# A mixer and MoE trunk: GpSimd's low parts of weights in four operations, its adaLN products in two

**Profile.** The page is one execution under the profiler, slowest core; times in us unless marked ns, Lnnn a source line. Parts: engine busy times, 40 slices in busy tenths (PEclk is TensorE's granted clock), DMA queues, the critical chain, the costliest instruction groups (busy, mean ns, idle before and its releaser), DMA issues.

```text
span 1846.2 us, 23028 instructions
## 1 busy us (share of the span) xinstructions
PE 1617.7 (88%) x8880; PEld 1360.8 (74%) x8880; DVE 1081.1 (59%) x1794; ACT 741.0 (40%) x1035; POOL 790.2 (43%) x291
## 2 busy tenths in 40 slices
PE   5799987899999989999659999879989988999992
PEld 5687775668777768888548877666877776888881
DVE  5426548555666664777451444766465565487774
ACT  1333244533323242767333323552333224356660
POOL 2334444255464534444234434315436353435442
PEclk9999998899999998999869999889999999999996
DMA  8245354245644237899442232222332312779994
GB/s 286 69 137 168 97 151 146 83 133 159 188 148 149 69 108 269 309 382 382 166 164 92 87 111 80 91 72 81 114 126 80 107 66 91 283 271 381 383 366 164
DMA packets 249210, 314.23 MB, mean 170 GB/s; under 512 B 8448, under 2 KB 196480, under 8 KB 249088
## 3 DMA queue, kind: packets, MB, share of 16 engines
q1 hardware_dynamic: 231568, 255.38, 42.0%
q10 hardware_dynamic: 12368, 38.35, 5.4%
q0 software_dynamic: 5152, 18.88, 2.8%
HBM read 268.54 MB, written 44.04 MB: 169 GB/s over the span
## 4 chain that ended last, share of the span: by engine, by line
PE 54%; DVE 22%; DMA 6%; POOL 6%; ACT 6%; issue 5%; ACTq 1%; SPq 1%; DVEq 0%; POOLq 0%
PE pj L454 13%; PE pj L455 13%; PE pj L456 13%; PE ov L625 4%; DVE hT_lo L1690 4%; ACT hT_hi L926 3%; POOL w_lo L1855 3%; PE tr L617 2%; DMA raw<-in_w_in 2%; POOL merged L1883 2%; DVE val L1761 2%; DVE aux L1502 2%; DVE hT_lo L1714 1%; PE sc L609 1%; DVE w_lo L1690 1%
## 5 line engine op out<-in xcount | busy, mean ns | idle before, releaser
L454 PE MATMUL pj<-w_hi,hT_hi 128*128 128x256 f32 (+3 forms) x1744 | 618.7, 355 | 20.8 <-POOL w_lo L1855 14.6
L1855 POOL TENSOR_TENSOR w_lo<-raw,w_hi 128x2048 fp32r<-128x2048 f32 (+2 forms) x85 | 391.5, 4606 | 552.3 <-ACT w_hi L926 552.2
L455 PE MATMUL pj<-w_lo,hT_hi 128*128 128x256 f32 (+3 forms) x1744 | 597.2, 342 | 0.0
L456 PE MATMUL pj<-w_hi,hT_lo 128*128 128x256 f32 (+3 forms) x1744 | 596.8, 342 | 0.0
L454 PEld LDWEIGHTS pj<-w_hi,hT_hi 128*128 128x128 f32 x1744 | 337.8, 194 | 78.1 <-POOL w_lo L1855 20.6
L456 PEld LDWEIGHTS pj<-w_hi,hT_lo 128*128 128x128 f32 x1744 | 336.0, 193 | 37.3
L455 PEld LDWEIGHTS pj<-w_lo,hT_hi 128*128 128x128 f32 x1744 | 337.0, 193 | 32.3 <-issue 0.5
L926 ACT ACTIVATE w_hi<-raw 128x2048 fp32r<-128x2048 f32 (+2 forms) x94 | 178.3, 1897 | 199.2 <-PE pj L456 139.0
L1849 POOL TENSOR_TENSOR raw<-raw,cond 128x1024 f32<-128x1024 f32 x80 | 152.7, 1915 | 149.3 <-DMA raw<-in_w_ada 149.3
L1310 DVE TENSOR_REDUCE ada_part<-raw 128x128 f32<-128x1024 f32 x80 | 158.4, 1980 | 1.7 <-POOL raw L1849 1.7
L1069 ACT ACTIVATE logit<-logit,mneg 128x128 f32<-128x128 f32 (+1 forms) x96 | 54.0, 563 | 213.6 <-DVE mneg L1494 213.6
(11 more groups left out here) (321 smaller groups left out, 2611.8 us busy)
## 6 DMA issues: line engine op xcount, KB each, us to landing
raw<-in_w_in SPq DMA_DIRECT2D x48, 1024.0 KB, 6.3
raw<-in_w_ada SPq DMA_DIRECT2D x80, 512.0 KB, 4.0
y_rows<-val ACTq DMA_DIRECT2D x34, 512.0 KB, 6.8
x_rows<-mask SPq DMA_DIRECT2D x23, 512.0 KB, 8.0
raw<-in_e_up SPq DMA_DIRECT2D x11, 1024.0 KB, 13.8
gate<-in_e_up SPq DMA_DIRECT2D x11, 1024.0 KB, 13.3
gate<-in_e_gate SPq DMA_DIRECT2D x10, 1024.0 KB, 12.4
merged<-in_e_down SPq DMA_DIRECT2D x10, 1024.0 KB, 11.3
```

Of the source, the lines that this page charges most:

```text
L454: nc.tensor.matmul(dst, sta[0], mov[0], start=first, stop=False)
L455: nc.tensor.matmul(dst, sta[0], mov[1], start=False, stop=False)
L456: return nc.tensor.matmul(dst, sta[1], mov[0], start=False, stop=final)
L1855: nc.gpsimd.tensor_tensor(wlo(p), raws(p), whi(p).bitcast(F32), ALU.subtract).then_inc(*ev("w_low_by_pool", p))
```

**Timings so far.**

- time, median of three: 1848.75 us
- profiled execution, its own time: 1848.02 us
- its span: 1846.2 us
- TensorE matmuls busy: 1617.7 us (88%)
- VectorE busy: 1081.1 us (59%)
- ScalarE busy: 741.0 us (40%)
- GpSimd busy, instructions: 790.2 us (43%), 291
- chain of waits: PE, DVE, DMA, POOL, ACT: 54%, 22%, 6%, 6%, 6%
- adaLN products on GpSimd (L1849): 80, 1915 ns each
- idle TensorE and its weight load before L454, until a low part (L1855): 14.6 us in 33 waits and 20.6 us in 31

**Task.**

```python
for l in range(DEPTH):
    mod = (cond @ w_ada[l] + b_ada[l])[:, None, :]          # adaLN, 1024 -> 6 * 1024
    sh_m, sc_m, g_m, sh_f, sc_f, g_f = jnp.split(mod, 6, axis=-1)
    h = rms_norm(x, norm_mix_g[l]) * (1.0 + sc_m) + sh_m
    x = x + g_m * token_mixers(h, ...)
    h = rms_norm(x, norm_ffn_g[l]) * (1.0 + sc_f) + sh_f
    x = x + g_f * moe_ffn(h, ...)

# token_mixers:
proj = h @ w_in                                            # four mixers' columns, then their gates
...
merged = gates[:, :, 0] * (branches[0] @ w_branch[0])
for i in range(1, N_BRANCH):
    merged = merged + gates[:, :, i] * (branches[i] @ w_branch[i])
return merged @ w_out
```

**Patch.** A low part that GpSimd makes is now four subtractions over a quarter of the columns each, and only the last of them tells the others that it is ready. The experts' pieces, and the pieces whose parts lie in `hT_hi` and `hT_lo`, keep their one operation. An adaLN product of a half chunk (8 groups of 128 columns) is two operations of four groups. Nothing is moved to another engine, and the order of the jobs stays.

```diff
@@ -1846,14 +1846,22 @@
                     if pieces[p][0] == "ada_half":
                         pool.wait_ge(*af(f"raw{slot_of[p]}_loaded", p))
                         w = rawp(p).rearrange("p (k n) -> p k n", k=KC)
-                        nc.gpsimd.tensor_tensor(w, w, cond[:].unsqueeze(2).to_broadcast([P, KC, P]), ALU.mult).then_inc(
-                            *ev("ada_weighed", p))
+                        for k in range(0, KC, 4):
+                            ins = nc.gpsimd.tensor_tensor(w[:, k:k + 4], w[:, k:k + 4],
+                                                          cond[:, k:k + 4].unsqueeze(2).to_broadcast([P, 4, P]), ALU.mult)
+                        ins.then_inc(*ev("ada_weighed", p))
                         made[0] += 1
                         continue
                     pool.wait_ge(*af("w_high", p))
                     with if_used(cnt, pool, used, block_of(p) if used is not None else 0):
-                        nc.gpsimd.tensor_tensor(wlo(p), raws(p), whi(p).bitcast(F32), ALU.subtract).then_inc(
-                            *ev("w_low_by_pool", p))
+                        if split_slot[p] == 2 or pieces[p][0].endswith("_e"):
+                            ins = nc.gpsimd.tensor_tensor(wlo(p), raws(p), whi(p).bitcast(F32), ALU.subtract)
+                        else:
+                            n = width(p) // 4
+                            for i in range(0, width(p), n):
+                                ins = nc.gpsimd.tensor_tensor(wlo(p)[:, i:i + n], raws(p)[:, i:i + n],
+                                                              whi(p)[:, i:i + n].bitcast(F32), ALU.subtract)
+                        ins.then_inc(*ev("w_low_by_pool", p))
                     made[0] += 1
```

**Effect.** The kernel now needs 1.5% less time.

The kernel after the change takes 1819.9 us (median; 1814.05 to 1824.03), against 1848.85 us before: a ratio of 0.9846, 95% interval 0.9821 to 0.9871, or 28.5 us less (23.9 to 33.1). In a second set of runs the same kernel stood at 0.9869 (0.9834 to 0.9904), 24.2 us less. The profiled execution has a span of 1822.2 us, 24.0 us under that of before.

The account below looks back on a forecast made before the run. TensorE, 88% busy, was taken to bound the kernel, stopping in the mixers when attention waits for VectorE. From 1848.85 us: 23 us of waiting saved, less 8 price, less 3 for other paths, gave 1837 us, range 1823 to 1850.

Parts of the forecast that it names:

- The mechanism: In the two mixers' attention chain, one long GpSimd operation holds back a VectorE operation on SBUF until it is over.
- GpSimd's added work: On GpSimd, 0.51 us more per low part over 76, about 0.17 us per adaLN product over 80: 52 us.
- The price on the path: On the chain, about ten low parts and some products lengthened, with VectorE's operations slipping in between quarters: 8 us.
- Half of 46 us of waiting saved: VectorE's waiting in the mixers, 21 us in the first layer and 25 in the second; half counted as saved, 23 us.
- paths nearly as long: Other paths nearly as long as the chain: 3 us taken off the remaining 15 us.
- The other side: Mixer's half of TensorE's 64 low-part waits each grow 0.5 us or more, saving only 8: near 1857 us; slower 0.14.

**Why the prediction was right in its direction and wrong in its size.**

The kernel became 28.5 us faster in one set of runs and 24.2 us in another, where 12 us was forecast. The main cause is that VectorE is held for the length of one GpSimd operation, and the change makes those operations short: VectorE's busy time fell from 1081.1 to 1051.0 us for the same 1,794 instructions. A VectorE operation on four columns that met a low part took 4.54 us before the change, 2.38 us with low parts in halves and 1.27 us in quarters. With just as many GpSimd operations and as much GpSimd time, but one of each four over nearly all the columns, it took 4.54 us again, and the kernel was 2.6 us slower than before (1.5 faster to 6.6 slower) instead of 24 to 28 us faster. So the pieces do it, not the number of operations or the later end of the low parts. The low parts in quarters were run alone too, with the adaLN products left whole: 18.7 us less, against 2.2 us with only the products split.

The Trainium skill, page "SBUF — State Buffer", section "Who interferes with whom", says that a VectorE instruction with two SBUF inputs contends with a GpSimd instruction that reads SBUF, that one in a two-port mode does so too, and that the second of the two fully blocks. The traces here agree for the scan and the product with it, which have two SBUF inputs (3.53 us and 4.59 us before the change where they met a low part). The scalar operation over four columns, with one, was held as well (4.54 us); in which mode it ran, the trace does not show. They agree too for what the same section leaves free, `tensor_reduce` on trn2: the 80 reductions of adaLN halves took 1.92 to 2.04 us each before the change, also the 17 that began while a low part was being made.

- *The mechanism: VectorE's long pieces on the chain are waiting for GpSimd, and short GpSimd operations let it in.* Right, as above. It acts where it was placed: the second mixer's attention became 10.4 and 6.2 us shorter in the two layers, and its ten low parts alone, in quarters, gave 10.5 us.
- *GpSimd's added work: 52 us, most of it off the path.* Right: 56 us more busy time, 0.56 us for each whole low part and 0.19 us for each product.
- *The price on the path: 8 us.* Too high for the added operations: the same number of them with the hold left as long as it was cost 2.6 us, and 6.6 us at the end of the interval. The 8 us also held VectorE's operations slipping in between quarters, and that part was not measured by itself.
- *Half of 46 us of waiting saved, 23 us, less 3 us for paths nearly as long.* This is the step that failed: it counted waiting of VectorE and stopped there, with no term for the time of TensorE's matmuls. The time in which TensorE does no matmul fell from 228.5 to 220.4 us in one profiled execution of the changed kernel and to 217.3 us in another, so by 8.1 and 11.2 us, no more than the 12 us of the whole sum. The same 8,880 matmuls took 15.9 and 13.1 us less (1617.7 us before, 1601.8 and 1604.6 after). That part goes with the granted clock, whose mean rose from 0.939 to 0.951 and 0.948. The trace shows how a hold costs twice. Before the change TensorE stood 4.75 us for the scan and the product at 313 to 318 us. The granted clock was then 0.50, the lower of its two levels (1.2 GHz), for the next 6.3 us, and TensorE worked through all of them. After the change the same place has a wait of 2.08 us, and the clock is 0.73 over the next 6.4 us. TensorE's timeline at that place (start us, length us, in brackets the idle time ahead and what ended it), and then the windows around it, before:

```profile
318.71 0.56 PE L500 MATMUL tr<-const,ada_part 128*128 128x1 f32 x2 [4.75 <-DVE probT L1511]
```

```profile
302.00:318.70 16.70, 10.96 (x58) 8.34 (x57) 14.04 (x17) 9.96 (x18) 9.33 (x4) 0.99 0.73 221
318.70:325.00 6.30, 6.29 (x17) 4.76 (x18) 4.95 (x9) 2.48 (x6) 1.42 (x1) 0.50 0.00 0
```

And the same two views after:

```profile
309.67 0.35 PE L500 MATMUL tr<-const,ada_part 128*128 128x1 f32 x2 [2.08 <-DVE probT L1511]
```

```profile
295.00:309.60 14.60, 11.54 (x60) 8.78 (x58) 11.99 (x18) 10.33 (x19) 6.76 (x6) 1.00 0.83 253
309.60:316.00 6.40, 6.22 (x21) 4.56 (x21) 5.87 (x9) 2.31 (x5) 6.40 (x5) 0.73 0.00 0
```

The clock's share is read from these traces; no run separated it from the waits that come ahead of it. In the other kernels the matmuls' time goes with the clock as well: with the long operation left in one piece the clock was 0.939 and matmuls were busy for 1620.8 us, with only the second mixer's ten low parts in quarters 0.944 and 1610.1 us, with halves 0.945 and 1611.0 us, with the low parts alone in quarters 0.951 and 1601.2 us. How much of it the change itself gives back stays open. In the two stretches of the second mixer, where the holds are, matmuls took 4.9 and 6.9 us less in the two traces of the change. The rest lies elsewhere, where the clock also differs between executions of the same instructions: the 339 matmuls from 1060 to 1130 us took 67.1 us before at a clock of 0.95, and 64.3 us at 1.00 with only the second mixer's low parts in quarters, which changes nothing in that stretch; in the two traces of the change they took 65.9 us at 0.98 and 67.1 us at 0.95. Over the executions on record the mean clock was 0.938 to 0.944 before the change and 0.944 to 0.954 after it.

- *Half of the waiting is saved.* Not evenly. Where single operations were held, nearly three quarters went (4.54 to 1.27 us). The two waits of 5.30 and 5.39 us ahead of the third mixer's rotary step, counted among the 46 us, did not go at all: they are 5.92 and 5.80 us after.
- *The other side: TensorE's waits for low parts grow, by 16 us in all.* They grew little. In the matmul queue they were 14.6 us in 33 places before; after, they are 17.3 us in 34: 11.9 us in 31 for the low parts left whole and 5.4 us in 3 for those in quarters. In the queue of weight loads they went from 20.6 to 22.9 us.

So the sum's 12 us came from two entries that were both too large, 20 us of waiting saved and a price of 8, and one that was missing. With the price at the measured 2.6 us, the fall of TensorE's idle time leaves about 11 to 14 us of waiting saved (an estimate: 8.1 and 11.2 us, plus 2.6). The missing entry, the matmuls' time, was 15.9 and 13.1 us, more than the whole forecast.

**What to carry to other kernels.**

Where VectorE and GpSimd work on SBUF side by side, read the longest VectorE operations against GpSimd's timeline: a four-column operation that takes 4.5 us is a wait, and cutting the GpSimd operation into pieces shortens it, at about 0.2 us of GpSimd for each added piece. Cut those that meet the critical chain first; here the 10 of 76 low parts beside the second mixer gave over a third of the gain. When adding up what this is worth, give a stop of TensorE its own length and also the stretch at half clock that the trace shows behind it.

**What was not expected.**

One hold did not give way to the pieces. Ahead of the third mixer's rotary step GpSimd issues the load of the relative bias and then makes a low part. A VectorE operation over 64 columns starts as the load is issued and ends only after all four quarters; timeline after, GpSimd and then VectorE (start us, length us):

```profile
365.52 0.96 POOL L1870 DMA_DIRECT2D aux<-in_rel  x1
366.50 4.95 POOL L1862 TENSOR_TENSOR w_lo<-raw,w_hi 128x512 fp32r<-128x512 f32 x4
...
365.62 5.92 DVE L1426 TENSOR_TENSOR gate<-proj,cosb 128x64 f32<-128x64 f32 x1 [1.02 <-POOL merged L1891]
371.47 0.21 DVE L1427 TENSOR_TENSOR gate<-proj,sinb 128x64 f32<-128x64 f32 x1
```

The next operation of the same size takes 0.21 us. At the places above VectorE got in after a quarter or two; here it did not, in either layer, and with low parts in halves it waited 5.53 and 5.65 us at the same place. Whether the load issued just before is the reason was not tried.
